# Layer 1's input stage: the two key-latent tiles computed as a seventh Strassen pair, their square sums in the second plain tile behind it

**Profile.** How to read it: one execution, slowest core, us unless ns; L and a number is a source line. 1 busy time by engine, 2 the same in 40 slices (tenths; PEclk the granted TensorE clock), 3 DMA queues, 4 the chain that set the end, 5 groups by cost and what they waited for, 6 DMA issues and landing times.

```text
span 1544.8 us, 28926 instructions
## 1 busy us (share of the span) xinstructions
PE 1521.3 (98%) x10940; PEld 1428.2 (92%) x10940; DVE 970.6 (63%) x1804; ACT 659.8 (43%) x1410; POOL 633.8 (41%) x697
## 2 busy tenths in 40 slices
PE   9999999999999999999999999999999999999998
PEld 8999999999999999999998668999999999977897
DVE  7966557776776767675757555003678798289315
ACT  7533223444444444444444353102355444389421
POOL 2654334233433333333332533551224565289622
PEclk9999999999999999999999999999999999999999
DMA  4233322111111111111115986668833345354233
GB/s 180 97 109 110 117 79 72 32 52 45 56 45 46 45 46 58 46 49 42 49 49 180 333 294 235 206 224 321 289 134 123 123 165 199 127 154 137 76 137 124
DMA packets 107980, 193.34 MB, mean 125 GB/s; under 512 B 10450, under 2 KB 70499, under 8 KB 107555
## 3 DMA queue, kind: packets, MB, share of 16 engines
q1 hardware_dynamic: 96260, 153.98, 29.6%
q10 hardware_dynamic: 6208, 21.26, 3.6%
q0 software_dynamic: 5376, 16.26, 2.9%
HBM read 137.36 MB, written 56.18 MB: 125 GB/s over the span
## 4 chain that ended last, share of the span: by engine, by line
PE 87%; DVE 3%; SPq 2%; ACT 2%; POOL 2%; DMA 2%; issue 1%; DVEq 0%; ACTq 0%
PE ps L3024 11%; PE ps L1383 9%; PE ps L3139 8%; PE ps L817 7%; PE ps L900 7%; PE ps L1453 7%; PE ps L3290 4%; PE ps L1435 4%; PE ps L1396 3%; PE ps L1389 3%; PE ps L1418 2%; PE ps L129 2%; PE ps L1419 2%; PE ps L1420 2%; PE ps L1421 2%; PE ps L1422 2%
## 5 line engine op out<-in xcount | busy, mean ns | idle before, releaser
L1078 POOL TENSOR_SCALAR b_prob<-b_prob,b_share 128x896 f32<-128x896 f32 (+7 forms) x128 | 96.9, 759 | 299.7 <-DVE b_share L1298 298.5
L1174 ACT ACTIVATE b_pth<-ps 128x512 fp32r<-128x512 f32 (+1 forms) x160 | 86.1, 555 | 89.0 <-PE ps L1435 80.5
L1166 ACT ACTIVATE b_prob<-ps,b_least 128x896 f32<-128x896 f32 (+7 forms) x128 | 94.8, 743 | 57.9 <-DVE b_least L1290 57.6
L1290 DVE CUSTOM_DVE_ANT_0 ps<-ps,b_mask 128x896 f32<-128x896 f32 (+7 forms) x128 | 97.4, 761 | 29.4 <-PE ps L1422 28.0
L1303 DVE TENSOR_TENSOR b_ptl<-ps,b_pth 128x512 fp32r<-128x512 f32 (+1 forms) x160 | 99.2, 632 | 20.7 <-ACT b_pth L1174 19.8
L1383 PE MATMUL ps<-cqh,b_w_hi 128*128 128x344 f32 x300 | 97.2, 324 | 0.3 <-DVE b_ql L1228 0.3
L1383 PE MATMUL ps<-cql,b_w_hi 128*128 128x344 f32 x300 | 96.2, 321 | 0.0
L1383 PE MATMUL ps<-cqh,b_w_lo 128*128 128x344 f32 x300 | 95.9, 320 | 0.0
L1453 PE MATMUL ps<-b_pth,b_vh 128*128 128x256 f32 x320 | 91.3, 285 | 2.0 <-DVE b_ov L1314 1.8
L1453 PE MATMUL ps<-b_pth,b_vl 128*128 128x256 f32 x320 | 89.6, 280 | 0.0
L1453 PE MATMUL ps<-b_ptl,b_vh 128*128 128x256 f32 x320 | 89.4, 280 | 0.0
(11 more groups left out here) (465 smaller groups left out, 5038.5 us busy)
## 6 DMA issues: line engine op xcount, KB each, us to landing
w_raw_d<-in_w_tiles SPq DMA_DIRECT2D x26, 512.0 KB, 4.3
c_pages<-in_cache_pages SPq DMA_DIRECT2D x80, 160.0 KB, 3.8
gate_scratch<-a_stage ACTq DMA_DIRECT2D x16, 512.0 KB, 2.6
o_scratch<-b_ov POOLq DMA_DIRECT2D x64, 128.0 KB, 2.7
q_scratch<-f_qst ACTq DMA_DIRECT2D x16, 512.0 KB, 3.6
s_q<-q_scratch SPq DMA_DIRECT2D x32, 256.0 KB, 3.9
b_gate<-gate_scratch SPq DMA_DIRECT2D x60, 128.0 KB, 2.7
c_pages<-in_cache_pages POOLq DMA_DIRECT2D x48, 160.0 KB, 4.3
```

What stands on the lines that cost most here:

```text
L1078: nc.gpsimd.tensor_scalar(prob[:, n % 4, 0:keys], prob[:, n % 4, 0:keys], share[:, n % 4:n % 4 + 1], 1.0, ALU.mult, ALU.mult).then_inc(nor ...
L1290: nc.vector.tensor_tensor_reduce(scores_of(n, t), scores_of(n, t), mask_of(t), 1.0, FAR, ALU.add, ALU.min, least[:, n % 4:n % 4 + 1]).then ...
```

**Old kernel.**

- median of three runs: 1547.94 us
- profiled execution, its own time: 1546.95 us
- its span: 1544.8 us
- TensorE matmul busy: 1521.3 us (98%)
- VectorE, ScalarE, GpSimd busy: 63%, 43%, 41%
- granted TensorE clock: 1.0 throughout

**Task.**

```python
z = h @ w_in                                   # h: RMS-normed rows, D_MODEL = 1024
cq = rmsnorm(z[..., :512], q_norm)             # query latents: tiles 0 to 3
ckv = rmsnorm(z[..., 512:768], kv_norm)        # key latents: tiles 4 and 5
kpe = z[..., 768:832]                          # rotary key: tile 6 (with its swapped copy)
gate = z[..., 832:]                            # 16 gate tiles, N_Z = 7 and up
...
kpe = apply_rope(kpe, cos, sin)
```

**Change tried.** The pairs are listed in `PAIR_TILES`, and tiles 4 and 5 become the seventh entry. They leave the list of plain tiles, which has nine now; behind the pairs come tiles 0, 1, 2, 3 and the last two gates. The seventh pair's result stays in `stage`, where the key latents lay before, with no gate function and no store. The squares of tiles 4 and 5 wait for the pair's last join, and their addition on VectorE stands ahead of the read of the first plain tile. The square sums of the keys are made inside the second plain tile behind the pairs (before: inside the third), and the inversion of the roots follows that tile's read. The load of the first plain tile behind the pairs waits for all the pairs' splits, because the last pair now uses the other raw buffer.

```diff
--- before.py
+++ after.py
@@ -261,12 +261,13 @@
 N_AHEAD = 6
 
 
-N_PAIRS = 6
+PAIR_TILES = tuple((N_Z + 2 + 2 * p, N_Z + 3 + 2 * p) for p in range(6)) + ((4, 5),)
+N_PAIRS = len(PAIR_TILES)
 N_PROD = 7
 HALF = TOK // 2
 QW = HALF // 2
 KH = KT // 2
-STD_TILES = (N_Z, N_Z + 1, 6, 4, 5, 0, 1, 2, 3, N_MIN - 2, N_MIN - 1)
+STD_TILES = (N_Z, N_Z + 1, 6, 0, 1, 2, 3, N_MIN - 2, N_MIN - 1)
 STD_BANK = (3, 0, 4) + tuple(4 if i % 2 else 0 for i in range(3, len(STD_TILES)))
 STD_AT = {t: i for i, t in enumerate(STD_TILES)}
 N_STD = len(STD_TILES)
@@ -391,7 +392,7 @@
 
         def load_pair(p):
             for m in range(2):
-                nc.sync.dma_start(pair_raw[p % 2][:, m, :], a["w_tiles"][N_Z + 2 + 2 * p + m]).then_inc(raw_in[p % 2], 16)
+                nc.sync.dma_start(pair_raw[p % 2][:, m, :], a["w_tiles"][PAIR_TILES[p][m]]).then_inc(raw_in[p % 2], 16)
 
         load_std(0)
         load_x(0), load_x(1)
@@ -408,13 +409,13 @@
         for p in range(2, N_PAIRS):
             sp.wait_ge(p_split, N_PROD * (p - 1))
             load_pair(p)
-        sp.wait_ge(p_split, N_PROD * (N_PAIRS - 1))
+        sp.wait_ge(p_split, n_products)
         load_std(3)
         load_std(4)
         sp.wait_ge(p_done, n_products)
         for dst, src in ((g.cos, a["cos"]), (g.sin, a["sin"])):
             nc.sync.dma_start(dst[:], src).then_inc(consts_in, 16)
-        for i in range(5, 8):
+        for i in range(5, 7):
             sp.wait_ge(w.split, i - 1)
             load_std(i)
         sp.wait_ge(kr_add, 3)
@@ -422,7 +423,7 @@
         sp.wait_ge(z_norm, 2)
         for j in range(2):
             nc.sync.dma_start(a["new_ckv"][j], z[4 + j]).then_inc(new_out, 16)
-        for i in range(8, N_STD):
+        for i in range(7, N_STD):
             sp.wait_ge(w.split, i - 1)
             load_std(i)
         sp.wait_ge(new_out, 48)
@@ -516,7 +517,10 @@
             gate(h)
 
         def z_square(j):
-            act.wait_ge(job_read, STD_AT[j] + 1)
+            if j in (4, 5):
+                act.wait_ge(joined, join_no(N_PAIRS - 1, "c21_scaled"))
+            else:
+                act.wait_ge(job_read, STD_AT[j] + 1)
             nc.scalar.activation(z_squares[j], z[j], ACT.Square).then_inc(z_sq, 1)
 
         def roots(first, f, width, order):
@@ -569,11 +573,9 @@
                 if i == 0 and p:
                     act.wait_ge(joined, join_no(p - 1, "c21_scaled"))
                     gate(2 * p + 1)
-                if i == 5:
+                if i == 5 and p < N_PAIRS - 1:
                     act.wait_ge(joined, join_no(p, "c12_scaled"))
                     gate(2 * p + 2)
-        act.wait_ge(joined, join_no(N_PAIRS - 1, "c21_scaled"))
-        gate(2 * N_PAIRS + 1)
         act.wait_ge(kr_add, 3)
         for r in range(4):
             nc.scalar.activation(g.krh[32 * r:32 * r + 32, :], kr[32 * (r // 2):32 * (r // 2) + 32, 0:SEQ], ACT.Copy).then_inc(kr_hi, 1)
@@ -656,9 +658,6 @@
                     dve.wait_ge(z_hi, 2)
             else:
                 to = z[t]
-                if t in (4, 5):
-                    dve.wait_ge(gate_out[t - 4], 16 * (N_PAIRS + 1))
-                    dve.wait_ge(gate_kept, 2 * N_PAIRS + 1 + t - 4)
             nc.vector.tensor_tensor(chunks(to), ps[:, bank:bank + 3, 0:CH], chunks(spread[:]), ALU.mult).then_inc(job_read, 1)
 
         def join(p):
@@ -782,6 +781,7 @@
         for to, r, op in ((kr[0:32], slice(0, 32), ALU.add), (kr_up, slice(32, 64), ALU.subtract),
                           (kr[32:64], slice(32, 64), ALU.subtract)):
             nc.vector.tensor_tensor(to, kr[r], kr_part[r], op).then_inc(kr_add, 1)
+        add_z(5, 4)
         scale(3)
         dve.wait_ge(kr_hi, 4)
         for r in range(4):
@@ -789,24 +789,21 @@
             nc.vector.tensor_tensor(g.krl[32 * r:32 * r + 32, :], src[:, 0:SEQ], g.krh[ROPE * (r // 2):ROPE * (r // 2) + 32, :].bitcast(F32),
                                     ALU.subtract).then_inc(kr_lo, 1)
         scale(4)
-        add_z(5, 4)
-        scale(5)
         invert_keys()
         key_normal(0), key_normal(1)
         key_low(0), key_low(1)
+        add_z(1, 0)
+        scale(5)
+        add_z(2, 0)
         scale(6)
-        add_z(1, 0)
-        scale(7)
-        add_z(2, 0)
-        scale(8)
         add_z(3, 0)
         query_normals(0)
         query_lows(0)
         query_normals(1)
-        scale(9)
+        scale(7)
         query_lows(1)
         query_normals(2)
-        scale(10)
+        scale(8)
         query_lows(2)
 
     def tensor(pe):
@@ -868,7 +865,7 @@
             if ks[0] == 0:
                 pe.wait_ge(w.split, i + 1)
                 if i == 3:
-                    pe.wait_ge(joined, join_no(N_PAIRS - 1, "c12"))
+                    pe.wait_ge(joined, join_no(N_PAIRS - 1, "u3"))
                 elif i == 4:
                     pe.wait_ge(joined, join_no(N_PAIRS - 1, "c21"))
                 else:
@@ -920,11 +917,11 @@
         for p in range(N_PAIRS):
             for i in range(N_PROD):
                 product(p, i)
-        std_job(3), std_job(4)
-        job_with_sums(5, 0, 4, range(3), 4)
-        std_job(6), std_job(7), std_job(8)
-        job_with_sums(9, 3, 0, Q_CHUNKS, 3)
-        std_job(10)
+        std_job(3)
+        job_with_sums(4, 0, 4, range(3), 4)
+        std_job(5), std_job(6)
+        job_with_sums(7, 3, 0, Q_CHUNKS, 3)
+        std_job(8)
 
     def gates_stored(eng):
         for u in range(2):
```

**Forecast.** The prediction took TensorE, 98% busy, to bound the kernel. It summed -2.46 us of TensorE time and waits of 2.3 and 2.2 us to +2.0 us, so 1550.0 us, range 1546.8 to 1551.9.

**Outcome.** New time over old: 1.0044, so close to no change.

The changed kernel takes 1555.13 us, the median of six runs (1554.68 to 1556.56), against 1548.07 us of the kernel before in the same number of runs. The ratio is 1.0044, 95% interval 1.0031 to 1.0057: slower by 7.1 us. The profiled execution of the changed kernel took 1555.24 us, with a span of 1553.5 us.

A forecast was written before the change was run, and what follows sets the result against it.

The forecast's parts named there:

- The pair saves 2.46 us: On TensorE: two plain tiles of 11.36 us each go, one Strassen pair of 20.26 us comes; 2.46 us saved.
- A first wait of 2.3 us for the square sums: Second plain tile behind the pairs: TensorE wants the sum at 188.06, the addition ends near 190.3; about 2.3 us.
- A second wait of 2.2 us at the last tile: Last plain tile: the key chain to its split takes 38.0 us, TensorE arrives after 35.8 us; about 2.2 us late.
- the +2.0 us of the prediction: Whole kernel: -2.46 us of TensorE time plus waits of 2.3 and 2.2 us, giving 1550.0 us.
- the kernel without the two waits: Whole kernel: if neither new TensorE wait appears, the time is 1545.5 us.

**Why the prediction was wrong.**

The prediction was 1550.0 us, within 0.2% of the kernel before, with a range up to 1551.9; the kernel took 1555.13 us, 0.44% more than the kernel before.

**The main cause.** The change saves 2.46 us of TensorE time and makes TensorE stand still twice, for 2.24 us ahead of the key square sums and for 3.13 us ahead of the last gate tile; behind the second wait the granted clock fell to the lower level and six groups of matmuls took 1.64 us more. In the profiled executions the attention starts 5.8 us later (270.9 against 265.1). These four terms make 4.55 us; the pairs also began 0.76 us later, in work that the change does not touch, and the remaining 0.5 us was not traced. The medians lie 7.1 us apart; the 1.3 us between that and 5.8 us are within the noise, since the interval of the ratio is 4.8 to 8.8 us. That the two orders make the waits was shown by putting them right, on another chip, where the changed kernel itself was not run: with the two squares moved ahead of the rotary copies on ScalarE the first wait went (ratio to the kernel before 1.0020, where the changed kernel has 1.0044), with the last tile split ahead of the weight units on GpSimd the second went together with the half clock behind it (also 1.0020), and with both edits the ratio was 1.0002, interval 0.9992 to 1.0012.

**The pair saves 2.46 us: right.** The pair took 20.26 us, from one step of its joining to the same step of the pair ahead, and the two plain tiles that went had taken 11.36 us each. With both edits the attention starts 1.1 us earlier than before the change, which is about the saving less a later start of the pairs (0.3 us), a longer wait ahead of one of their products (1.3 us in place of 1.0) and a wait of 0.5 us for the query squares.

**A first wait of 2.3 us for the square sums: right.** It was 2.24 us, for the reason given: the squares stood behind the rotary copies and ended at 209.95, 0.9 us after TensorE had got to the sums (at 209.03), and VectorE's addition of 1.23 us came behind them.

**A second wait of 2.2 us at the last tile: right in kind, too small.** It was 3.13 us. The prediction took the time from the read of the tile with the square sums to the end of the first split whose load hangs on the key norms from the kernel before, 20.36 us. In the changed kernel it took 21.64 us (219.00 to 240.64): the split began 0.76 us later behind that read, when its load had landed, and took 4.04 us in place of 3.5. The rest of the chain, from there to the end of the last split, took 17.19 us where 17.6 was predicted.

**What failed: the sum ended when the waits ended.** The prediction counted each wait at its own length and let TensorE go on at full pace, with everything behind unchanged. It had no term for the granted clock, which was 1.00 in the page of before. Behind the 3.13 us wait it averaged 0.79 over 8 us, and that cost 1.64 us at once. This is the largest of the terms that take the attention's start from the +2.0 us of the prediction to +5.8 us; the second wait was 0.9 us longer, the pairs began 0.76 us later, and 0.5 us was not traced. The same wait of 3.13 us at another time, in the kernel with the squares moved, brought the same fall; without that wait the clock stayed at 1.00. The first wait, 2.24 us, brought none, but a wait's length alone does not decide: in the kernel before, shifted by more matmuls, one of 2.11 us had the clock at 0.79 behind it. The Trainium skill's page "TensorE: Matmul & The Clock Gate", in "Part 1: The HAM clock gate", says that the slow clock is the default state and that activity releases it, and names 1.2 and 2.4 GHz as the two levels. The trace agrees with the lower level: while the clock was low a group started every 0.86 us, which is 3 x 344 columns at 1.2 GHz, against 0.47 us at full clock.

**What stays open: whether a delay is passed on one to one.** The prediction left everything behind the stage unchanged. In the two profiled executions the distance grew from 5.8 us at the attention's start to 8.7 us at the last projection: by 0.5 us and 1.6 us at two more half-clock stretches, at 1156 and at 1320 us (0.57 over 4 us each), where the kernel before does the same work at 1.00, and by 0.7 us near 1428 us, where a load came late. But the profiled execution of the kernel before was a fast one: it took 1546.95 us at a mean clock of 1.000, and six others took 1547.51 to 1549.92 us. On the experiments' chip 27 executions of the kernel before had mean clocks of 0.997 to 0.999, so stretches of this kind come there too, on average as many as with both edits (0.9983 and 0.9984). With the squares moved alone, where the second wait stays, the average was 0.9971, lower by about one stretch, the one behind that wait. So it is not shown that the change brings more of the later stretches.

A shift alone does not settle it either. The kernel before with 36 more matmuls in the last gate tile, a shift of 5.7 us without any wait there, was 11.2 us late by the last projection of its profiled execution, with the clock low at 952 and 1320 us and with 2.8 us of waits for the load that came late above, against 0.5 us before. But its median was 7.2 us above the kernel before on the same chip, and the interval of its ratio, 4.3 to 9.0 us, holds the bare shift.

Why the falls come where they come is open. In the profiles they lie at 1156 and 1320 us in the changed kernel, 1152 and 1368 with the squares moved, 924 and 1316 with the last tile split first, 1148 and 1312 with both edits, 952 and 1320 in the shifted kernel. The Trainium skill's page "TensorE: Matmul & The Clock Gate", in "Part 1: The HAM clock gate", says that the monitor's window runs freely and does not restart with the kernel; no run here can show that, but it fits falls that appear in one execution and not in another at the same work.

**Where the saving goes even without the waits.** The prediction put the kernel without the two waits at 1545.5 us, 2.46 us faster than before; with both edits it was level with the kernel before, and the interval of the ratio (0.9992 to 1.0012) does not hold that saving. The mean clocks were the same (0.9984 and 0.9983), so the clock does not account for it. The attention's first query product starts 1.1 us earlier, and its first score 0.5 us later (274.1 against 273.6), since it waits 1.27 us for VectorE's low query rows. VectorE, which makes the query norms ahead of those rows, is the end of the stage: with both edits it had no idle time from 245.19 us until the low query rows were done at 273.98 us. Its four products of a chunk took 4.76 us beside GpSimd's weight splits, 3.88 us in the kernel before, where GpSimd fell idle halfway, and 2.04 us when GpSimd was idle. That GpSimd's work is what slows them is inferred from the overlap and was not isolated.

**What to carry to other kernels.**

When work is taken from a stage that TensorE bounds, list what other engines did in program order during that work, and what those engines owe at the new, earlier deadline: here two pieces of work sat behind others that were not yet due, and moving each ahead removed its wait. Price a new TensorE wait at more than its length: read the granted clock behind it. Do not read a difference of two or three microseconds far behind the changed stage from one profile of each kernel: here single executions of the kernel before were 7 us apart, with mean clocks of 0.997 to 0.999. Before counting a saving as the kernel's, look at which engine finishes the stage next; here VectorE was within a microsecond of TensorE.

**What the runs showed of the hardware.**

TensorE's clock fell behind an idle of 3.13 us twice (in the changed kernel and with the squares moved) and not behind one of 2.24 us, yet it fell behind one of 2.11 us in the shifted kernel: the length of an idle time alone did not tell. It also fell around 1320 us in the changed kernel, where its profile shows only 0.24 us of idle, behind 1.95 us of narrow matmuls (64 rows, 4 columns); the profiled execution of the kernel before runs the same matmuls with the same 0.24 us and stays at 1.00. VectorE's four products of 128 x 344 took between 2.04 us, with GpSimd idle, and 4.87 us, beside its weight splits with the last tile split first.
